# A hybrid attention and delta-rule layer: loads of the delta rule placed by the attention's score counter, output weights loaded in 16 transfers

## The edit

SyncE no longer follows the table of units. For each step it takes the half steps between its first unit and that of the next step, cuts them in nine, and at each cut waits until the attention's scores of that half step are done, then issues one transfer: the two of EG for the next step, the two of BQ for the one after, the two of GR three steps ahead, the two of KV two steps ahead, and last the stores of y. The waits that release the buffers stay, at the first of each pair. On GpSimd the output weights are loaded one row block (0.5 MB) at a time into four slots, at the first step of each pair of steps, and each load is cast at the second.

```diff
--- before.py
+++ after.py
@@ -1054,7 +1054,10 @@
         NBLK = len(blocks)
         HB = NT
         NH = NBLK * HB
-        due = collections.Counter(half_step_of_units(NCH, NBLK, HB))
+        order = half_step_of_units(NCH, NBLK, HB)
+        due = collections.Counter(order)
+        start_of = [order[7 * (s + 1)] for s in range(NCH + 1)] + [NH - 1, NH - 1]
+        due_sp = collections.Counter(start_of[s] + k * (start_of[s + 1] - start_of[s]) // 9 for s in range(NCH + 1) for k in range(9))
         acc = lambda a: ps[:, 4, a * 129:a * 129 + 129]
         stores = []
         for g, i0, w in blocks:
@@ -1073,35 +1076,31 @@
         chunk = lambda cc: (mix(cc)[1], NCH - 1 - mix(cc)[1])
 
         def delta_sp():
-            def load_bq(cc):
-                if cc >= 3:
+            def load_bq(cc, p):
+                if cc >= 3 and p == 0:
                     sp.wait_ge(p_kk, cc - 2)
                     sp.wait_ge(g_kq, 2 * (cc - 2))
-                for p in range(2):
-                    sp.dma_start(out=BQ[cc % 3][:, p], in_=c.qk_s[chunk(cc)[p]]).then_inc(d_bq[cc % 3], 16)
-
-            def load_kv(cc):
-                if cc >= 3:
+                sp.dma_start(out=BQ[cc % 3][:, p], in_=c.qk_s[chunk(cc)[p]]).then_inc(d_bq[cc % 3], 16)
+
+            def load_kv(cc, p):
+                if cc >= 3 and p == 0:
                     sp.wait_ge(v_z, cc - 2)
                     sp.wait_ge(g_ktl, 2 * (cc - 2))
-                for p in range(2):
-                    sp.dma_start(out=KV[cc % 3][half(p)].rearrange("t a d -> t (a d)"), in_=c.kv_s[lo(cc)[p], :]).then_inc(d_kv[cc % 3], 16)
-
-            def load_gr(cc):
+                sp.dma_start(out=KV[cc % 3][half(p)].rearrange("t a d -> t (a d)"), in_=c.kv_s[lo(cc)[p], :]).then_inc(d_kv[cc % 3], 16)
+
+            def load_gr(cc, p):
                 ph, m = mix(cc)
-                if cc >= 1:
+                if cc >= 1 and p == 0:
                     sp.wait_ge(g_t, 4 * (cc - 1) + 2)
-                for p in range(2):
-                    sp.dma_start(out=GR[half(p)].rearrange("p k h i -> p k (h i)"),
-                                 in_=c.gr_s[ph, p, :, m, :].unsqueeze(0).to_broadcast([64, 2, 256])).then_inc(d_gr, 16)
-
-            def load_eg(cc):
+                sp.dma_start(out=GR[half(p)].rearrange("p k h i -> p k (h i)"),
+                             in_=c.gr_s[ph, p, :, m, :].unsqueeze(0).to_broadcast([64, 2, 256])).then_inc(d_gr, 16)
+
+            def load_eg(cc, p):
                 ph, m = mix(cc)
-                if cc >= 2:
+                if cc >= 2 and p == 0:
                     sp.wait_ge(g_kq, 2 * (cc - 1))
-                for p in range(2):
-                    sp.dma_start(out=EG[cc % 2][:, p].rearrange("d h i -> d (h i)"),
-                                 in_=c.eg_s[ph, p, m:m + 1, :].to_broadcast([128, 256])).then_inc(d_eg[cc % 2], 16)
+                sp.dma_start(out=EG[cc % 2][:, p].rearrange("d h i -> d (h i)"),
+                             in_=c.eg_s[ph, p, m:m + 1, :].to_broadcast([128, 256])).then_inc(d_eg[cc % 2], 16)
 
             def store_y(cc):
                 n = cc - H
@@ -1111,28 +1110,18 @@
                     sp.dma_start(out=c.y_s[lo(cc)[p], 1024:1536], in_=yb[n % 2][half(p)].rearrange("p h d -> p (h d)")).then_inc(d_y[n % 2], 16)
 
             sp.dma_start(out=mskb[:], in_=c.msk_d.rearrange("p (a b) -> p a b", a=7)[:, 5:7]).then_inc(d_msk, 16)
-            load_bq(0)
-            load_gr(0)
-            load_kv(0)
-            load_bq(1)
-            load_eg(0)
-            load_kv(1)
-            load_gr(1)
-            load_gr(2)
-            for s in range(-1, NCH + 2):
-                for u in UNITS:
-                    if s >= 0:
-                        if u == "b1" and s + 1 < NCH:
-                            load_eg(s + 1)
-                        if u == "z4" and s + 2 < NCH:
-                            load_bq(s + 2)
-                        if u == "b3" and s + 3 < NCH:
-                            load_gr(s + 3)
-                        if u == "z3" and s + 2 < NCH:
-                            load_kv(s + 2)
-                        if u == "b4" and s - 2 >= H:
-                            store_y(s - 2)
-                    yield
+            for load, cc in ((load_bq, 0), (load_gr, 0), (load_kv, 0), (load_bq, 1), (load_eg, 0), (load_kv, 1), (load_gr, 1), (load_gr, 2)):
+                for p in range(2):
+                    load(cc, p)
+            for s in range(NCH + 2):
+                for load, ahead in ((load_eg, 1), (load_bq, 2), (load_gr, 3), (load_kv, 2)):
+                    for p in range(2):
+                        yield
+                        if s + ahead < NCH:
+                            load(s + ahead, p)
+                yield
+                if s - 2 >= H:
+                    store_y(s - 2)
             for j in range(2):
                 sp.wait_ge(d_y[j], 32 * (H // 2))
 
@@ -1497,13 +1486,12 @@
                 pool.tensor_tensor(osq[:], osum[:], osum[:], ALU.mult).then_inc(g_sq, 1)
 
             def load_wo(k):
-                if k >= 1:
-                    pool.wait_ge(w_cast, 4 * k)
-                pool.dma_start(out=wos, in_=w_out_v[:, 4 * k:4 * k + 4, :]).then_inc(w_load, 16)
+                if k >= 4:
+                    pool.wait_ge(w_cast, k - 3)
+                pool.dma_start(out=wos[:, k % 4, :], in_=w_out_v[:, k, :]).then_inc(w_load, 16)
 
             def cast_wo(k):
-                if k % 4 == 0:
-                    pool.wait_ge(w_load, 16 * (k // 4 + 1 + 1))
+                pool.wait_ge(w_load, 16 * (k + 2))
                 if 8 <= k < 12:
                     pool.tensor_tensor(c.wo[:, k, :], wos[:, k % 4, :], dwt[:, 0].to_broadcast([128, 1024]), ALU.mult).then_inc(w_cast, 1)
                 else:
@@ -1517,7 +1505,6 @@
             decay(1)
             beta_mask(1)
             decay_a(1)
-            load_wo(0)
             for s in range(NCH + 2):
                 if s - 2 >= H:
                     square(s - 2)
@@ -1533,14 +1520,15 @@
                     tail(s)
                 if s + 2 < NCH:
                     decay_a(s + 2)
+                if s % WS == 0 and s // WS < 16:
+                    load_wo(s // WS)
                 if s % WS == WS - 1 and s // WS < 16:
                     cast_wo(s // WS)
-                    if s // WS % 4 == 3 and s // WS < 15:
-                        load_wo(s // WS // 4 + 1)
 
         def sp_program():
             sp.dma_start(out=qt[0][:], in_=c.qT_s[0][:, 0:384]).then_inc(a_q[0], 16)
             delta = delta_sp()
+            next(delta)
 
             def load_q(b):
                 g, i0, w = blocks[b]
@@ -1561,7 +1549,9 @@
                     load_q(b + 1)
                 if r == 6 and b >= 1:
                     store_q(b - 1)
-                for k in range(due[hh]):
+                if due_sp[hh]:
+                    sp.wait_ge(a_s, hh + 1)
+                for k in range(due_sp[hh]):
                     next(delta, None)
                 if hh == NH - NH // 20:
                     sp.wait_ge(w_cast, 16)
```

## The computation

```python
def reference(x, mem, ..., w_out, norm_post_w):
    h = rms_norm(x, norm_pre_w[l])
    aq, ak, av, bqkv, ba, bb, mq, z = jnp.split(h @ w_in[l], pts, axis=-1)
    y_a = axial_gqa_attention(aq, ak, av)          # 8 heads, 2 key heads, all 4096 keys
    y_b = bidir_gated_deltanet(bq, bk, bv, ...)    # 4 heads, chunks of 64, both directions
    y_m = memory_cross_attention(mq, mk, mv)
    mix = jnp.concatenate([y_a, rms_norm(y_b, delta_norm_w[l]), y_m], axis=-1) * jax.nn.silu(z)
    x = x + rms_norm(mix @ w_out[l], norm_post_w[l])

def gated_delta_rule_chunked(q, k, v, g, beta):    # per direction and head, n = 64 chunks
    g = cumsum(g); decay = exp(g_i - g_j) where i >= j
    t_mat = where(strict, (k_beta @ k.T) * decay, 0) + eye
    u, w = triangular_solve(t_mat, [v * beta, k_beta * exp(g)])
    def step(state, inp):
        v_new = uc - wc @ state
        o = qc @ state + ac @ v_new
        state = state * dc + kc.T @ v_new
```

## The kernel as it stood

| | us |
|---|---|
| time, median of 3 runs | 2697.62 |
| lowest, highest | 2675.07, 2712.82 |
| the profiled execution's own time | 2677.28 |
| its span, slowest core (core 6) | 2675.7 |
| spans of all cores | 2640.9 to 2675.7 |
| granted clock of the cores | 0.976 to 0.981 |
| main stage, first to last score product | 914.2 to 2398.9 |

### Its profile

How to read it: one execution, slowest core, us unless ns; L and a number is a source line. 1 busy time by engine, 2 the same in 40 slices (tenths; PEclk the granted TensorE clock), 3 DMA queues, 4 the chain that set the end, 5 groups by cost and what they waited for, 6 DMA issues and landing times. The chain is left out here.

```text
span 2675.7 us, 95423 instructions; the slowest of 8 cores (2640.9 to 2675.7 us)
## 1 busy us (share of the span) xinstructions
PE 2464.9 (92%) x35230; PEld 1655.9 (62%) x35230; DVE 1617.8 (60%) x2641; ACT 1728.5 (65%) x4086; POOL 1098.7 (41%) x1098
## 2 busy tenths in 40 slices
PE   4898999999999799999899899999989999988998
PEld 2454344664444377787677677777777787764554
DVE  4787677426777346666566566666656667653444
ACT  4786798524444377787687677787767788871221
POOL 5888554241010144544455445445435455420000
PEclk9999999999999899999999999999999999998999
DMA  7663425444114343322322333333333333219883
GB/s 214 197 173 91 106 49 110 99 114 130 64 65 129 79 90 62 93 67 59 88 64 61 92 63 61 60 68 70 65 51 72 66 72 75 67 53 306 274 273 122
DMA packets 319199, 275.30 MB, mean 103 GB/s; under 512 B 162816, under 2 KB 282640, under 8 KB 318496
## 3 DMA queue, kind: packets, MB, share of 16 engines
q1 hardware_dynamic: 304752, 216.12, 33.8%
q0 software_dynamic: 14000, 53.07, 5.9%
HBM read 189.02 MB, written 80.08 MB: 101 GB/s over the span
## 5 line engine op out<-in xcount | busy, mean ns | idle before, releaser
L1616 ACT ACTIVATE sb_pT<-ps 128x384 bf16<-128x384 f32 (+1 forms) x2752 | 1093.8, 515 | 334.3 <-PE ps L1586 331.8
L1603 PE MATMUL ps<-sb_arena,sb_pT 128*128 128x129 bf16 x8192 | 925.3, 222 | 33.7 <-issue 32.7
L1586 PE MATMUL ps<-sb_qt,sb_arena 128*128 128x384 bf16 (+1 forms) x2752 | 908.1, 331 | 31.0 <-issue 15.1
L1603 PEld LDWEIGHTS ps<-sb_arena,sb_pT 128*128 128x128 bf16 x8192 | 699.7, 99 | 218.8 <-issue 49.5
L1586 PEld LDWEIGHTS ps<-sb_qt,sb_arena 128*128 128x128 bf16 x2752 | 271.6, 99 | 60.6 <-issue 36.8
L1288 DVE TENSOR_TENSOR sb_NI<-ps,sb_msk 128x256 f32<-128x256 f32 x192 | 81.6, 425 | 277.3 <-PE ps L1147 276.3
L784 PE MATMUL ps<-sb_hT,sb_wbf 128*128 128x512 bf16 x1024 | 237.3, 379 | 1.1 <-DVE sb_fst L941 1.1
L716 PE MATMUL ps<-sb_hT,sb_wbf 128*128 128x512 bf16 x768 | 184.9, 385 | 16.1 <-PEq L104 11.8
L1491 POOL TENSOR_TENSOR sb_Sp<-sb_St,sb_EDC 128x512 f32<-128x512 f32 x126 | 130.1, 1041 | 137.1 <-DVE sb_St L1351 136.7
L1289 DVE COPY sb_W<-ps 128x768 f32<-128x768 f32 x192 | 181.9, 948 | 0.0
L1750 PE MATMUL ps<-sb_wo,sb_mx 128*128 128x512 bf16 x768 | 178.2, 382 | 0.0
(11 more groups left out here) (226 smaller groups left out, 4263.3 us busy)
## 6 DMA issues: line engine op xcount, KB each, us to landing
sb_xt<-x SPq DMA_DIRECT2D x64, 512.0 KB, 5.1
sb_arena<-w_in POOLq DMA_DIRECT2D x10, 2048.0 KB, 10.5
szT_s<-sb_fst SPq DMA_DIRECT2D x128, 128.0 KB, 1.9
sb_BQ<-qk_s SPq DMA_DIRECT2D x128, 128.0 KB, 5.1
sb_GR<-gr_s SPq DMA_DIRECT2D x128, 128.0 KB, 4.6
sb_KV<-kv_s SPq DMA_DIRECT2D x128, 128.0 KB, 2.9
sb_EG<-eg_s SPq DMA_DIRECT2D x128, 128.0 KB, 4.9
sb_sz<-szT_s SPq DMA_DIRECT2D x32, 512.0 KB, 8.5
```

The lines of the kernel that those rows point to most:

```text
L1586: pe.matmul(ps[:, hh % 4, 0:w * 128], kT[g][:, n * 128:(n + 1) * 128], qt[b % 2][:, 0:w * 128], start=True, stop=True).then_inc(a_s, 1)
L1603: i = pe.matmul(acc(a), pT[hh % NP][:, hs(a)], vp[g][:, kt, 0:129], start=(kt == 0 and a == 0), stop=(kt == NT - 1 and a == w - 1))
L1616: act.activation(out=pT[hh % NP][:, 0:w], in_=ps[:, hh % 4, 0:w], func=AF.Exp, scale=SCALE).then_inc(a_p, 1)
```

## A guess before measuring

TensorE was taken to set the main stage's pace, with 72 us of issue waits; a third going, about -22 us, and 0 for GpSimd's extra transfers, took a 2698 us median to 2676 us, range 2640 to 2706 us.

## Measured

Faster: a run takes 3.1% less time than it did.

The kernel after takes 2614.21 us (median of 4 runs, lowest 2601.22) against 2687.94 us for the kernel before (median of 4): a ratio of 0.9691, 95% interval 0.9603 to 0.9778. In some executions of either kernel the cores of one die show a lower granted clock and the time is some per cent longer (2837.78 us in one of the four after), and since the ratios here and in the experiments leave these out, 0.9691 is not the ratio of the two medians. The profiled execution of the kernel after took 2608.46 us, the slowest core's span is 2606.9 us (2570.1 to 2606.9 over the cores), where the one before had 2675.7. The granted clock, which lay between 0.976 and 0.981 on the eight cores, lies between 0.983 and 0.987 now.

The account below looks back on a forecast made before the run.

Parts of the forecast that it names:

- TensorE is the pace of the main stage: Main stage, 914 to 2405 us: TensorE is busy 89 to 96 us of each 100 and almost never waits on loads.
- the waits without a releaser are late instruction packets: TensorE's main-stage issue waits, 72 us in 52 waits, were read as late instruction fetches behind SyncE's load packets.
- one wait of 4.01 us: TensorE issue wait ending at 1942.13; SyncE issued KV, EG and GR pairs in quick succession in the ten microseconds before.
- a third of the 72 us of such waits would go: TensorE's issue waits in the main stage: spreading the loads removes a third, about -22 us.
- three lines of the waits: TensorE's main-stage issue waits at three source lines: 32.7 + 24.4 + 15.1 = 72 us, longest 4.6 us.
- a wait costs its own length: TensorE, main stage: a third of the issue waits gone was counted as about -22 us of kernel time.
- parting the weight loads and GpSimd's twelve more issues: 2 MB weight loads become 0.5 MB; GpSimd's twelve more transfers, about 1 us each, over 700 half-idle us: 0.
- no load would come late by the tie to the scores: Main-stage loads: GR and EG come 7 us or more ahead, against landings of 4.6 and 4.9 us.
- its strongest way to the other side: SyncE's in-order queue: decay loads 1 us late in each of 64 steps stop TensorE, 2762 us; slower by over 2%: 0.04.
- the small chance (0.09) of a gain of over 2%: Whole kernel: faster by over 2% has chance 0.09, since it needs three quarters of TensorE's issue waits gone.

## Review

### Why the prediction was right in its cause and wrong in its size

The main cause of the measured outcome: TensorE stalls where its next instructions come late, since their DMA packets stand behind loads that SyncE issued in a bunch, and the clock is lowered after about one stall in three. With the loads of a step spread over it, "issue" time in the main stage fell from 67.8 to 25.1 us a core, TensorE's busy time on the same matmuls from 1375.6 to 1356.3 us, and the kernel from 2687.94 to 2614.21 us (0.9691). With the loads put back into one bunch a step, but the waits for the scores kept, it took 2673.58 us, 1.0043 of the kernel before, and with the old places but most of the delta rule's packets away 2606.91 us, 0.9776 of it.

- That TensorE is the pace of the main stage, and waits there for almost no load: right. It is busy 1375.6 of 1469.2 us before, and of what is left 67.8 us has no releaser in the profile; the rest ends on ScalarE, VectorE and, once, the first queries.
- That the waits without a releaser are late instruction packets: right, though it was read from one wait of 4.01 us and from the two instruction queues on the page, which is thin. In that wait a 16384-byte packet of queue 8 ends at 1940.74 and TensorE goes on at 1942.13. Over all cores the 216 idle times of 0.8 us or more without a releaser all end 1.1 to 1.9 us after such a packet has ended, and on each core all of them lie a multiple of 256 TensorE instructions apart, which is one packet's worth (76322 instructions, 298 packets). With the shorter ones at the same places they are 63.3 of the 64.9 us a core without a releaser, 930 to 2300 us. This leaves no room for a wait on data, or for loads that slow TensorE's own reads. A packet was followed by such a stall in 68 of 136 cases with the DMA engines over 0.8 busy in the 3 us ahead of it, and in 16 of 732 under 0.2. The Trainium skill, "Runtime: NRT & Kernel Launch", section "Instruction fetch mechanics", says that a sequencer fetches its instructions by a DMA queue of its own in blocks of 16 KiB, 256 instructions, and that crossing into a new block is mostly hidden: the packet's size and the count of 256 agree here, and most crossings are hidden (216 of some 1850 stalled for 0.8 us or more), but not where the DMA engines are crowded. The Trainium skill, "DMA: Bandwidth & Descriptors", section "Issuing engines are not separate DMA queues", says that transfers started by ScalarE, SyncE or GpSimd run on the same 16 DMA engines and interleave; the runs agree in so far as loads that SyncE issues hold up another queue's packets.
- That a third of the 72 us of such waits would go, 22 us: this is the term that failed. 63% went (42.7 of 67.8 us a core, as an average). A third was a guess with no row behind it. The page hinted at more: landings of 5 us for BQ, EG and GR against 2.9 for KV may mean that some loads queued behind others, and a spread that gives each pair some 5 us of its own would take away most such meetings; this is an argument after the event, and it would have given no exact share. The sum also took three lines of the waits and left out smaller ones: all "issue" of that core was 82.7 us, not 72.
- That a wait costs its own length, so that 22 us less waiting is 22 us less time: this was taken for granted, and it is the second half of the error. Around the wait of 4.01 us, in the kernel before, by windows (PE busy, PE weight load, VectorE, ScalarE, GpSimd, then granted clock, DMA share, GB/s):

```profile
1935.00:1938.00 3.00, 3.00 (x39) 2.37 (x36) 2.85 (x6) 3.00 (x9) 2.86 (x5) 1.00 0.86 86
1938.00:1942.00 4.00, 0.12 (x2) 0.00 (x0) 0.00 (x0) 1.47 (x5) 1.38 (x2) 1.00 0.35 100
1942.00:1946.00 4.00, 3.87 (x83) 3.15 (x84) 1.52 (x3) 0.49 (x1) 0.00 (x0) 0.57 0.03 7
1946.00:1950.00 4.00, 3.96 (x87) 3.14 (x83) 2.29 (x7) 3.96 (x11) 2.52 (x3) 1.00 0.08 25
```

  The DMA engines are 0.86 busy, TensorE then sits idle for four us, and after it works for four us at a granted clock of 0.57, most of it at 1.2 and not 2.4 GHz. Time at the half clock fell from 37.5 to 5.3 us a core; at half speed these 32.2 us are worth some 16 us (an estimate), which answers to most of the 19.3 us of busy time that went. It is no single case: in the kernel before, the clock fell to half 66 times between 960 and 2300 us on the eight cores, and each time during an idle time of 0.8 us or more without a releaser, or at most 1.5 us after its end; there were 210 of them, so that about two in three left the clock as it was. Over the 48 cores of six kernels profiled, the stage's length follows the issue time with 1.46 us for each us of it (correlation 0.993; among the eight cores of one kernel alone the slope is anything from 1.0 to 2.1, so 1.46 is the price between kernels). With 63% and 1.46 the prediction's own 72 us give 72 x 0.63 x 1.46 = 66 us, not 22.
- That parting the weight loads and GpSimd's twelve more issues are worth nothing: within what the runs can tell. Alone they gave 0.9972 (0.9919 to 1.0025); the spread loads alone gave 0.9755 (0.9672 to 0.9837).
- That no load would come late by the tie to the scores: right. That loads tied to the scores could come late and give 2762 us was its strongest way to the other side; in the main stage of the kernel after nothing waits for EG, BQ or KV, and GpSimd waits for GR 13.7 us in two waits, where it had waited 16.2 us in two before.
- The range (2640 to 2706 us) was set around a gain of 22 us and left 2614 outside; the small chance (0.09) of a gain of over 2%, 54 us, rested on the statement that this would need three quarters of the waits gone. It needed about half: 54 us / 1.46 = 37 us of 67.8.

What stays open: which loads hinder the packets most, and how far apart is enough. Two of the kernels tried have all pairs about 5 us apart; the one before has three pairs in 3.2 to 4.4 us and the fourth 2 to 12 us behind, another four pairs in 5.1 us, and these two wait alike (67.8 and 69.7 us a core). Nothing between was tried. Why the clock fell in about one stall in three and not in the others isn't shown either.

### What to carry to other kernels

Where an unrolled kernel keeps TensorE near 95% busy and its longest waits have no releaser, look at when the DMA engines are crowded. Loads that nobody waits for can still stop the engine that sets the pace, by its instructions. Spread small loads evenly over the loop, by waits on a counter of the pace-setting engine, rather than let the queue issue them as soon as buffers are free; this cost nothing here and gave 3%. Price a stall of TensorE at more than its length (1.46 times here), since the clock may fall behind it. To tell such stalls, see whether they lie a multiple of 256 of the engine's instructions apart.

### What the runs showed of the hardware that was not expected

In the kernel before an instruction packet of 16384 bytes took 0.96 us (median) with the DMA engines over 0.8 busy in the 3 us ahead of it, and 1.20 us under 0.2 (in the kernel with the loads of a step in one bunch 1.15 against 1.11): once it has begun it is hardly moved more slowly in a crowd, so most of the delay lies ahead of its start. It can be seen against the block of 256 instructions that TensorE is at: packets that end a stall begin 4.9 us (median) after TensorE began that block, the others 2.1 us (when a packet was asked for, the trace doesn't show). After a stall TensorE goes on 1.44 us (median) after the packet's end. Mean DMA load doesn't tell of it: the DMA engines' share from 914 to 2300 us was 0.34 in the kernel before, 0.33 in the one with the loads in one bunch and 0.35 in the kernel after.
